# First sixteen modulation blocks as two-column products on TensorE, with the first two projection weight tiles loaded among them

## The chip, the cores and the metric
One Trainium2 chip; the program runs on one core. The metric is the device time of one execution in microseconds, lower is better. Before the change the three runs shown gave 3362.2, 3362.8 and 3366.27 us; the median is 3362.8 us.

## What is computed
A two-layer transformer with conditioning: a gated linear attention mixer in layer 0, latent attention in layer 1, each followed by a convolutional feed-forward block. There are 256 context tokens and 1024 latent tokens of width 1024. Each layer's norms are modulated by vectors that come out of the conditioning vectors `c` (for the latent tokens) and `c_ctx` (for the context tokens):

```python
def modulation(cond, w, b):
    m = jax.nn.silu(cond) @ w + b
    return jnp.split(m[..., None, :], N_MOD, axis=-1)
```

The product has 6 x 1024 outputs per layer. Its first 16 blocks of 128 outputs are the shift and the scale of layer 0's first norm, `rmsnorm(x, w) * (1 + sc1) + sh1`, and nothing of that norm's output can be formed without them. The result of the norm, `h`, goes into the mixer's projections, of which the queries and keys (`h @ w_in`, 1024 columns) come first.

## The kernel before
Tokens lie along the free dimension: `x` is 128 partitions x 8 slabs (k, the model dimension) x 1280 tokens. Work is written as stages, each ended by a barrier over all engines; every engine has its own program within a stage, in the order in which the code lists it, and semaphores tie them together. The change touches the first stage only, in `gla_layer` (lines 2114 to 2123). What runs there, engine by engine:

- **SP's queue** (`Modulation.first`, lines 144 to 149): the conditioning vectors broadcast to all partitions (`cond`, 1 MB), the biases, then 16 blocks of modulation weights `adaw_first`, 0.5 MB each. Behind these, from `project` (lines 371 to 377): weight tile 0 of the projection, tile 1, then the later modulation blocks (`adaw_ring`, four slots, opened only when all of `h_lo` is made) with a projection tile before each share of them.
- **ScalarE**: issues the loads of `x` and some constants, applies Silu to `cond` (line 160), squares the 8 slabs of `x` (line 244) with two buffers in turn, then from the sums makes the inverse root (lines 250 to 255), and later `h_hi` (line 260).
- **TensorE**: adds up the squares (lines 303 to 308): for each slab three fp32 matmuls of 256, 512 and 512 columns against a matrix of ones, each of which the trace shows as two records. Then `project` (line 407) with the split weights: tiles 0 and 1 follow `h` slab by slab (`ready`), tiles 2 to 7 come after. Each product of the projection is three passes (high*high, high*low, low*high).
- **VectorE**: 32 dot products (line 131), one for each of 16 blocks and 2 conditioning vectors: a 128x1024 multiply with accumulation into a column of `c.mod`, each followed by a short read of the accumulator. Then `gain` (line 266), then per slab the scaling (line 284) and `h_lo` (line 295). After that, 64 more dot products for blocks 16 to 47 (`Modulation.later`).
- **GpSimd**: splits the low-rank gate weights `wg` (lines 534 and 536), then each projection tile into `w_hi` and `w_lo` (lines 395 and 398); last the first tile of the next stage's weights, `wvr` (lines 589 and 591), which waits for the last of the 64 dot products, because its buffer is that of the `adaw_ring`.

SP may not load projection tile 0 before GpSimd has reached `sem_inc(split, 2)` in `project` (line 389), which in GpSimd's program stands behind the split of `wg`.

Of the kernel before, what the change touches and what calls it, by code (L numbers as in the profile page):

```python
# [111 lines left out]
class Modulation:  # L112
# [18 lines left out]
        return dve.tensor_tensor_reduce(junk, w, self.cond[:, j, :], 1.0, self.bias[:, n:n + 1],  # L131
                                        ALU.mult, ALU.add, self.c.mod[:, n, j:j + 1])

    def first(self, block, x, x_d, cond_d, adab_d, normw_d, ones_d):

        c = self.c
        raw = c.at("adaw_first", 101, [P, self.FIRST, D])
        junk = c.at("adaw_product", 211, [P, 2, D])
        bias_in, cond_in, consts_in, cond_set, mod_set, eps_set = c.sems(
            "adab_in", "cond_in", "consts_in", "cond_set", "mod_set", "eps_set")  # L140
        x_in = [c.sem(f"x_in{k}") for k in range(KD)]
        w_in = [c.sem(f"adaw_in{n}") for n in range(self.FIRST)]

        @block.sync
        def _(sp):
            sp.dma_start(self.cond[:, :, :], cond_d.broadcast_to([P, 2, D])).then_inc(cond_in, 16)
            sp.dma_start(self.bias[:, :], adab_d).then_inc(bias_in, 16)
            for n in range(self.FIRST):
                sp.dma_start(raw[:, n, :], self.adaw_d[n]).then_inc(w_in[n], 16)

        @block.scalar
        def _(act):
            for k in range(KD):
                act.dma_start(x[:, k, :], x_d[:, k, :]).then_inc(x_in[k], 16)
                if k == 0:
                    for dst, src in ((c.ones[:, :], ones_d[0]), (c.normw[:, :, :], normw_d),
                                     (c.ident[:, :], ones_d[1])):
                        act.dma_start(dst, src).then_inc(consts_in, 16)
            act.wait_ge(cond_in, 16)
            act.activation(self.cond[:, :, :], self.cond[:, :, :], ACT.Silu).then_inc(cond_set, 1)  # L160

        @block.vector
        def _(dve):
            dve.memset(c.eps[:, :], EPS).then_inc(eps_set, 1)
            dve.memset(c.q_scale[:, 0:GH], GDK ** -0.5).then_inc(eps_set, 1)
            dve.memset(c.q_scale[:, GH:2 * GH], 1.0).then_inc(eps_set, 1)
            dve.wait_ge(bias_in, 16)
            dve.wait_ge(cond_set, 1)
            for n in range(self.FIRST):
                dve.wait_ge(w_in[n], 16)  # L170
                for j in range(2):
                    if n:
                        dve.wait_ge(mod_set, 2 * n + j - 1)
                    self.dot(dve, raw[:, n, :], n, j, junk[:, j, :]).then_inc(mod_set, 1)
            dve.wait_ge(mod_set, 2 * self.FIRST)
            dve.wait_ge(consts_in, 48)
        return x_in, consts_in, eps_set

    def later(self, block, blocks, conds, slots, kb, junk, tiles, opened=None):

# [27 lines left out]


def normalise(c, block, layer, which, x, h_hi, h_lo, kb, first, seqs, total=None, x_in=None, consts_in=None,  # L210
              eps_set=None):

# [86 lines left out]
    @block.tensor  # L299
    def _(pe):  # L300
        if x_in is not None:
            pe.wait_ge(consts_in, 48)
            for k in range(KD):
                pe.wait_ge(squared, k + 1)
                for t, m in groups:
                    mm = pe.matmul(c.psf[:, pad + t - first:pad + t - first + m], c.ones[:, :],
                                   wide[:, k % 2, t:t + m], start=(k == 0), stop=(k == KD - 1))
                mm.then_inc(added, 1)
            return
        if summing:  # L310
            pe.wait_ge(added, KD)
        for t, m in groups:
            mm = pe.matmul(c.psf[:, pad + t - first:pad + t - first + m], c.ones[:, :], total[:, t:t + m],
                           start=True, stop=True)
        mm.then_inc(summed, 1)
# [4 lines left out]
def weight_tiles(c, kb, kt):  # L320
    return (c.at("w_raw", kb, [P, 2, kt, P]), c.at("w_hi", kb + kt, [P, 2, kt, P], F32R),
            c.at("w_lo", kb + 2 * kt, [P, 2, kt, P], F32R))
# [23 lines left out]
    return raw, w_hi, w_lo  # L346


def project(c, block, w_d, tiles, kt, x_hi, x_lo, groups, kb, evacuate, on="scalar", beside=None,
            squares=None, ready=None, tokens=None, load_more=None, placed=None, spill=None):  # L350

# [17 lines left out]
    @block.sync  # L369
    def _(sp):  # L370
        if load_more is not None:
            for m in range(tiles):
                sp.wait_ge(split, m + 1)
                sp.dma_start(raw[:, m % 2, :, :], w_d[m]).then_inc(w_in[m % 2], 16)
                if m:
                    load_more(sp, m - 1)
            load_more(sp, tiles - 1)
            return
        with sp.Fori(have, tiles // 2, 1) as i:
            for s in range(2):  # L380
# [21 lines left out]
    def _(pe):  # L402
# [7 lines left out]

        if ready is not None:
            pe.wait_ge(split, 4)
            for k in range(kt):
                pe.wait_ge(ready, k + 1)
                for s in range(2):
                    for t, m in groups:
                        mm = product(s, k, 3 * s * BANK + pad + t - groups[0][0], t, m)
                    if k == kt - 1:
                        mm.then_inc(done, 1)
# [1682 lines left out]
def gla_layer(c, a, x0):  # L2102
    h_hi = c.at("h0_hi", 101, [P, KD, T], F32R)
    h_lo = c.at("h0_lo", 141, [P, KD, T], F32R)
    qk = c.at("qk", 21, [P, 2 * GH, T])
    g1 = c.at("g1", 213, [64, T])


    def keep(act, m, ps):
        return act.activation(qk[:, bass.ds(m, 1), :], ps.unsqueeze(1), ACT.Copy,  # L2110
                              scale=c.q_scale[:, bass.ds(m, 1)])
    modulate = Modulation(c, a["adaw"])
    with c.stage() as block:
        x_in, consts_in, eps_set = modulate.first(block, x0, a["xT"], a["cond"], a["adab"], a["normw"], a["eye"])
        low_rank = low_rank_weights(c, block, a["wg1"], 85)
        ready = normalise(c, block, 0, 0, x0, h_hi, h_lo, 181, 0, BOTH_SEQ, None, x_in, consts_in, eps_set)
        load_more, modulated = modulate.later(block, range(16, 48), lambda n: (0, 1), 4, 181,
                                              c.psf[:, 6 * BANK:8 * BANK], 2 * GH, (ready, KD))
        psum_read, split = project(c, block, a["wqk"], 2 * GH, KD, h_hi, h_lo, ALL, 61, keep, ready=ready,
                                   load_more=load_more)  # L2120
        gla_low_rank(c, block, low_rank, h_hi, h_lo, g1, psum_read)
        weights = first_value_weights(c, block, a["wvr"], split, modulated)
    gates = ScanGates(c)
    gla_values(c, a["wvr"], a["vr"], h_hi, h_lo, modulate, weights, gates, g1, a["w2"], a["tree"])
    v = c.at("v", 71, [P, NT, D])
    o = c.at("o", 111, [P, NT, D])
    gla_scan(c, qk, v, o, g1, gates, a["mask"], a["w2"], a["vr"])
    y_hi = c.at("y_hi", 21, [P, KD, T], F32R)
    y_lo = c.at("y_lo", 61, [P, KD, T], F32R)
    resid = c.at("resid", 141, [P, KD, T])  # L2130
    with c.stage() as block:
        tokens = gla_finish(c, block, o, y_hi, y_lo, a["gnorm"], a["vr"])
# [754 lines left out]
def lay_out(i):  # L2887
# [4 lines left out]
    a["xT"] = np.ascontiguousarray(tokens.reshape(T, KD, P).transpose(2, 1, 0))  # L2892
    a["cond"] = np.ascontiguousarray(np.stack([i["c"][0], i["c_ctx"]])[None])
    a["adaw"] = np.ascontiguousarray(np.concatenate([i["ada_w"][n].T for n in range(2)]).reshape(96, P, D))
    a["adab"] = columns(i["ada_b"].reshape(-1))
    norms = np.stack([i["norm_mix_w"][0], i["norm_ffn_w"][0], i["norm_mix_w"][1], i["norm_ffn_w"][1]])
    a["normw"] = np.ascontiguousarray(norms.reshape(4, KD, P).transpose(2, 0, 1))
# [62 lines left out]
```

## Time and profile before

| | us |
|---|---|
| median of the runs | 3362.8 |
| the profiled execution | 3362.36 |
| its span in the trace | 3360.6 |
| TensorE busy over the span | 3021.8 (90%) |
| VectorE busy over the span | 2019.3 (60%) |
| `gain` starts (VectorE) | 57.2 |
| last `h_lo` ends (VectorE) | 83.0 |
| last load of the first stage's split ends (GpSimd) | 200.7 |

The span is the time from the first instruction to the last; the 1.8 us between it and the execution's own time lie around it and don't depend on the kernel's inside. The whole-kernel shares say little about a change to the first 60 us, so the profile is read there by stretches. A PE matmul's duration includes its way through the array: consecutive records overlap, and the distance between starts is what one costs in a row of many. PEld is the load of the stationary operand, of which each matmul record has one. [...]

### The profile page before, as it was taken

To read this page: it belongs to the slowest core of one execution; us is meant where nothing else is said; L and a number is where in the kernel's file an instruction comes from. 1 tells how busy PE (TensorE), PEld (TensorE's weight loads), DVE (VectorE), ACT (ScalarE), POOL (GpSimd) and SP (SyncE) were. 2 spreads that over 40 slices of the span, in tenths; PEclk is the share of its full clock that TensorE was granted. 3 is DMA by queue.
4 is the path that set the end of the run, shared out by engine and by line. 5 is a ranking of instruction groups with operands and counts; after the bars stand their busy time and mean duration, and the time that the engine had idled before them with its cause. 6 is when DMAs were issued, how large, how long until landed. Compare 5 with 4: busy or idle time off the path is not lost. (4 is left out here: it accounts for less than half of the span.)

```text
span 3360.6 us, 56763 instructions
## 1 busy us (share of the span) xinstructions
PE 3021.8 (90%) x20258; PEld 2605.9 (78%) x20258; DVE 2019.3 (60%) x2829; ACT 1306.0 (39%) x2156; POOL 1528.1 (45%) x1249
## 2 busy tenths in 40 slices
PE   4999988986959999998998879999998799999999
PEld 3889966665849999998997647777777577777777
DVE  8987057788366555555565346666664565555555
ACT  3011155545044444443333325444442244444433
POOL 1322145552225666664764122221121377777787
PEclk8999999998969999999999969999999899999999
DMA  4558220002312232227322100000003122333724
GB/s 193 200 193 290 84 84 2 2 2 90 134 41 74 86 105 74 92 99 281 108 86 74 70 10 6 6 6 6 6 13 107 51 73 96 104 105 99 288 85 128
DMA packets 111704, 306.97 MB, mean 91 GB/s; under 512 B 12944, under 2 KB 26256, under 8 KB 108176
## 3 DMA queue, kind: packets, MB, share of 16 engines
q1 hardware_dynamic: 92208, 263.92, 23.2%
q10 hardware_dynamic: 19296, 40.26, 3.4%
q8 instruction: 140, 2.29, 0.3%
q14 instruction: 60, 0.49, 0.0%
HBM read 230.41 MB, written 73.73 MB: 91 GB/s over the span
## 5 line engine op out<-in xcount | busy, mean ns | idle before, releaser
L1638 PE MATMUL ps<-x_hi,w_hi 128*128 128x512 f32 (+3 forms) x1848 | 561.9, 343 | 76.4 <-DVE x_lo L1901 44.4
L1638 PE MATMUL ps<-x_hi,w_lo 128*128 128x512 f32 (+3 forms) x1848 | 555.0, 339 | 0.0
L1638 PEld LDWEIGHTS ps<-x_hi,w_hi 128*128 128x128 f32 x1848 | 333.2, 191 | 121.8 <-POOL w_lo L1506 39.9
L1506 POOL TENSOR_TENSOR w_lo<-up_raw,w_hi 128x512 fp32r<-128x512 f32 x176 | 233.8, 1329 | 288.8 <-ACT w_hi L1728 287.1
L1638 PEld LDWEIGHTS ps<-x_hi,w_lo 128*128 128x128 f32 x1848 | 334.5, 191 | 25.0
L2014 DVE TENSOR_TENSOR d_lo<-d_raw,d_hi 128x640 fp32r<-128x640 f32 (+1 forms) x154 | 205.7, 1343 | 217.3 <-ACT d_hi L1811 217.2
L1638 PE MATMUL ps<-x_low,w_hi 128*128 128x512 f32 (+3 forms) x1056 | 327.8, 337 | 0.0
L1557 POOL TENSOR_TENSOR dw_lo<-dn_a,dw_hi 128x512 fp32r<-128x512 f32 x154 | 220.0, 1430 | 162.5 <-ACT dw_hi L1808 162.4
L1655 PE MATMUL ps<-d_hi,dw_hi 128*128 128x320 f32 (+1 forms) x924 | 265.3, 341 | 25.4 <-DVE d_lo L2014 11.8
L843 POOL TENSOR_TENSOR k_decayed<-decay,qk 128x256 f32<-128x256 f32 (+1 forms) x240 | 194.1, 837 | 191.5 <-ACT decay L1008 191.5
L1655 PE MATMUL ps<-d_lo,dw_hi 128*128 128x320 f32 (+1 forms) x924 | 262.6, 339 | 0.0
L1655 PE MATMUL ps<-d_hi,dw_lo 128*128 128x320 f32 (+1 forms) x924 | 262.2, 338 | 0.0
L131 DVE CUSTOM_DVE_ANT_0 ps<-adaw_ring,cond,adab 128x1024 f32<-128x1024 f32 x128 | 205.0, 1602 | 50.6 <-DMA adaw_ring<-in_adaw 40.0
L1638 PE MATMUL ps<-x_lo,w_hi 128*128 128x320 f32 (+3 forms) x792 | 227.9, 342 | 0.0
L1506 POOL TENSOR_TENSOR w_lo<-w_sum,w_hi 128x512 fp32r<-128x512 f32 x132 | 173.7, 1316 | 106.8 <-ACT w_hi L1728 99.2
L1638 PEld LDWEIGHTS ps<-x_low,w_hi 128*128 128x128 f32 x1056 | 195.7, 190 | 13.0
L1808 ACT ACTIVATE dw_hi<-dn_a 128x512 fp32r (+1 forms) x154 | 97.2, 631 | 273.8 <-PE ps L1655 253.6
L1974 DVE SCALAR_TENSOR_TENSOR conv<-ps,conv_w,conv 128x1023 f32<-128x1023 f32 (+1 forms) x132 | 130.1, 1013 | 121.5 <-ACT conv L1735 121.5
L1655 PEld LDWEIGHTS ps<-d_hi,dw_hi 128*128 128x128 f32 x924 | 161.9, 189 | 47.1 <-issue 17.3
L2737 DVE TENSOR_TENSOR pt_lo<-ps,pt_hi 128x512 fp32r<-128x512 f32 (+1 forms) x192 | 114.6, 597 | 129.1 <-ACT pt_hi L2635 128.6
L395 POOL TENSOR_SCALAR w_hi<-w_raw 128x1024 fp32r<-128x1024 f32 x26 | 33.0, 1268 | 339.1 <-PE ps L407 213.2
L672 PE MATMUL ps<-wvr_hi,h_hi 128*128 128x256 f32 x640 | 182.6, 285 | 4.7 <-ACTq L701 4.7
(291 smaller groups left out, 7990.9 us busy)
## 6 DMA issues: line engine op xcount, KB each, us to landing
up_raw<-in_up SPq DMA_DIRECT2D x88, 512.0 KB, 4.1
adaw_ring<-in_adaw SPq DMA_DIRECT2D x80, 512.0 KB, 4.2
d_raw<-blocks SPq DMA_DIRECT2D x77, 320.0 KB, 2.9
d_raw<-blocks SPq DMA_DIRECT2D x77, 256.0 KB, 2.7
dn_a<-in_dn SPq DMA_DIRECT2D x16, 1024.0 KB, 6.9
blocks<-t SPq DMA_DIRECT2D x44, 320.0 KB, 4.4
blocks<-t SPq DMA_DIRECT2D x44, 256.0 KB, 4.0
vr<-vr_out ACTq DMA_DIRECT2D x80, 128.0 KB, 3.2
```

The costliest lines, as they stand in the source:

```text
L131: return dve.tensor_tensor_reduce(junk, w, self.cond[:, j, :], 1.0, self.bias[:, n:n + 1], ALU.mult, ALU.add, self.c.mod[:, n, j:j + 1])
L395: pool.tensor_scalar(w_hi[:, s, :, :], raw[:, s, :, :], 1.0, 1.0, ALU.mult, ALU.mult).then_inc(hi_set, 1)
L672: mm = pe.matmul(c.ps[:, u % RING, 0:W], a[:, k, t * P:(t + 1) * P], b[:, s, k, :], start=(k == 0 and a is h_hi and b is w_hi), stop=(k == ...
L843: pool.tensor_tensor(kd[u % 2][:, lo * P:hi * P].rearrange("p (b t) -> p b t", t=P), e[:, u % 2, (LEVEL + lo) * P:(LEVEL + hi) * P].rearra ...
L1506: pool.tensor_tensor(w_lo[ring][:, :, :], source, w_hi[ring][:, :, :].bitcast(F32), ALU.subtract).then_inc(w_split, 1)
L1557: pool.tensor_tensor(dw_lo[w][:, :], part(sources[q], k), dw_hi[w][:, :].bitcast(F32), ALU.subtract).then_inc(dw_split, 1)
L1638: mm = pe.matmul(c.psf[:, place[pos] + at:place[pos] + at + m], a[:, k, :], b[:, k, at:at + m], start=(k == 0 and a is w_hi[ring] and b is ...
L1655: mm = pe.matmul(c.psf[:, home(q, m) + at:home(q, m) + at + size], a[:, m * P:(m + 1) * P], b[:, at:at + size], start=(at_first and q not ...
L1808: act.activation(dw_hi[w][:, :], sources[q][:, bass.ds(k * BANK, BANK)], ACT.Copy).then_inc(dw_hi_set, 1)
L1974: dve.scalar_tensor_tensor(y[:, half, a + 1:b], u(half)[:, a:b - 1], cw[:, bass.ds(f * 8 + half * 4, 1)], y[:, half, a + 1:b], ALU.mult, A ...
L2014: dve.tensor_tensor(d_lo[ring][:, :], d_raw[ring][:, :], d_hi[ring][:, :].bitcast(F32), ALU.subtract).then_inc(d_split, 1)
L2737: dve.tensor_tensor(pt_lo[:, k0:k0 + w, at], c.psf[:, T_PS[n]:T_PS[n] + w * P].rearrange("p (k t) -> p k t", t=P), pt_hi[:, k0:k0 + w, at] ...
```

## The change
`Modulation.first` no longer computes the 16 blocks on VectorE. The weights are laid out on the host so that a block is 8 stationary tiles of 128x128 (`adaw_first`), and the two conditioning vectors come also as a small column array (8 KB, `column`), on which ScalarE applies Silu first. TensorE multiplies: for each block 8 accumulating fp32 matmuls of two columns, into one PSUM bank. `normalise` gets a callback, `between`, that puts two blocks behind the sums of each slab. VectorE then adds the biases to all 32 columns in one instruction. The loads of projection tiles 0 and 1 move into the row of modulation loads, behind blocks 9 and 11, and `split_placed` has GpSimd split them; `project` starts with these two placed (`have` is 1), and loads only tiles 2 to 7. The SP order of the later loads is as before, with one more wait for the placed split. Silu of the broadcast `cond` stays, since the later dot products use it.

```diff
-            for n in range(self.FIRST):
-                sp.dma_start(raw[:, n, :], self.adaw_d[n]).then_inc(w_in[n], 16)
+            for n in range(self.FIRST):
+                sp.dma_start(raw[:, n, :, :], first_d[n]).then_inc(w_in[n], 16)
+                if n in (9, 11):
+                    s = (n - 9) // 2
+                    sp.dma_start(w_raw[:, s, :, :], wqk_d[s]).then_inc(qk_in[s], 16)
...
+            act.wait_ge(column_in, 16)
+            act.activation(column[:, :, :], column[:, :, :], ACT.Silu).then_inc(column_set, 1)
             act.wait_ge(cond_in, 16)
-            act.activation(self.cond[:, :, :], self.cond[:, :, :], ACT.Silu).then_inc(cond_set, 1)
+            act.activation(self.cond[:, :, :], self.cond[:, :, :], ACT.Silu)
...
-            dve.wait_ge(cond_set, 1)
-            for n in range(self.FIRST):
-                dve.wait_ge(w_in[n], 16)
-                for j in range(2):
-                    if n:
-                        dve.wait_ge(mod_set, 2 * n + j - 1)
-                    self.dot(dve, raw[:, n, :], n, j, junk[:, j, :]).then_inc(mod_set, 1)
-            dve.wait_ge(mod_set, 2 * self.FIRST)
+            dve.wait_ge(multiplied, self.FIRST)
+            dve.tensor_tensor(c.mod[:, 0:self.FIRST, :], sums,
+                              self.bias[:, 0:self.FIRST].unsqueeze(2).broadcast_to([P, self.FIRST, 2]), ALU.add
+                              ).then_inc(mod_set, 1)
+            dve.wait_ge(mod_set, 1)
...
+        def multiply(pe, k):
+
+            if k == 0:
+                pe.wait_ge(column_set, 1)
+            for n in range(2 * k, 2 * k + 2):
+                pe.wait_ge(w_in[n], 16)
+                for q in range(KD):
+                    mm = pe.matmul(sums[:, n, :], raw[:, n, q, :], column[:, q, :], start=(q == 0),
+                                   stop=(q == KD - 1))
+                mm.then_inc(multiplied, 1)
...
@@ in normalise, behind the sums of slab k
                 mm.then_inc(added, 1)
+                between(pe, k)
...
+def split_placed(c, block, tiles, w_in):
...
+    @block.gpsimd
+    def _(pool):
+        for s in range(2):
+            pool.wait_ge(w_in[s], 16)
+            pool.tensor_scalar(w_hi[:, s, :, :], raw[:, s, :, :], 1.0, 1.0, ALU.mult, ALU.mult
+                               ).then_inc(hi_set, 1)
+            pool.wait_ge(hi_set, s + 1)
+            pool.tensor_tensor(w_lo[:, s, :, :], raw[:, s, :, :], w_hi[:, s, :, :].bitcast(F32),
+                               ALU.subtract).then_inc(split, 1)
...
@@ in project, SP's program
             for m in range(tiles):
-                sp.wait_ge(split, m + 1)
-                sp.dma_start(raw[:, m % 2, :, :], w_d[m]).then_inc(w_in[m % 2], 16)
+                if m >= 2 * have:
+                    if placed_split is not None:
+                        sp.wait_ge(placed_split, 2)
+                    sp.wait_ge(split, m + 1)
+                    sp.dma_start(raw[:, m % 2, :, :], w_d[m]).then_inc(w_in[m % 2], 16)
...
@@ in project, TensorE's program
             pe.wait_ge(split, 4)
+            if placed_split is not None:
+                pe.wait_ge(placed_split, 2)
```

## Rows read from the trace of the kernel before

**Rows 1.** Stretches of the first stage: us, each engine's busy time (instructions), PEclk, DMA share, GB/s
```profile
12.70:16.90 4.20, 4.08 (x6) 2.16 (x7) 4.20 (x9) 1.27 (x1) 0.00 (x0) 1.00 1.02 421
16.90:31.70 14.80, 13.87 (x37) 6.40 (x35) 14.08 (x23) 7.29 (x6) 0.00 (x0) 1.00 1.02 420
31.70:57.20 25.50, 2.42 (x6) 1.06 (x6) 25.25 (x33) 2.99 (x4) 12.48 (x6) 0.61 0.40 162
57.20:68.00 10.80, 5.52 (x16) 4.65 (x17) 10.68 (x15) 6.23 (x8) 0.00 (x0) 0.51 0.00 0
```

**Rows 2.** VectorE's groups, 9 to 57.1 us: line, operation, shapes, count | busy us, mean ns | idle
```profile
L131 DVE CUSTOM_DVE_ANT_0 adaw_product<-adaw_first,cond,adab 128x1024 f32<-128x1024 f32 x32 | 45.9, 1500 | 10.0 <-ACT cond L160 9.3 <-DMA adaw_first<-in_adaw 0.6
L131 DVE DVE_READ_ACCUMULATOR2_ANT mod<- 128x1 f32 x32 | 2.6, 82 | 0.0
```

**Rows 3.** VectorE in order of time around `gain`: start us, us, engine, line, operation
```profile
56.85 0.08 DVE L131 DVE_READ_ACCUMULATOR2_ANT mod<- 128x1 f32 x1
57.18 0.18 DVE L266 SCALAR_TENSOR_TENSOR gain<-mod,normw 128x16 f32<-128x16 f32 x1 [0.25 <-DVE mod L131]
57.48 0.48 DVE L284 SCALAR_TENSOR_TENSOR wide<-x,gain,rstd 128x256 f32<-128x256 f32 x1
```

**Rows 4.** TensorE in order of time, 12 to 36 us
```profile
12.82 13.24 PE L306 MATMUL ps<-wide,ones 128*128 128x256 f32 x30 [12.82 <-ACT wide L244]
...
29.25 2.42 PE L306 MATMUL ps<-wide,ones 128*128 128x256 f32 x6 [0.37 <-ACT wide L244]
32.09 2.42 PE L306 MATMUL ps<-wide,ones 128*128 128x256 f32 x6 [0.42 <-ACT wide L244]
```

**Rows 5.** SP's queue in order of time, to 90 us
```profile
1.68 22.32 SPq L149 DMA_DIRECT2D adaw_first<-in_adaw  x16
33.57 0.80 SPq L374 DMA_DIRECT2D w_raw<-in_wqk  x2
83.03 1.75 SPq L195 DMA_DIRECT2D adaw_ring<-in_adaw  x4
84.83 0.72 SPq L374 DMA_DIRECT2D w_raw<-in_wqk  x1
```

**Rows 6.** VectorE in order of time, from `h_lo`'s end
```profile
81.72 1.28 DVE L295 SCALAR_TENSOR_TENSOR h_lo<-wide,mod,h_hi 128x1024 fp32r<-128x1024 f32 x1
87.01 1.29 DVE L131 CUSTOM_DVE_ANT_0 ps<-adaw_ring,cond,adab 128x1024 f32<-128x1024 f32 x1 [4.00 <-DMA adaw_ring<-in_adaw]
```

**Rows 7.** VectorE's groups, 83 to 200 us
```profile
L131 DVE CUSTOM_DVE_ANT_0 ps<-adaw_ring,cond,adab 128x1024 f32<-128x1024 f32 x64 | 97.3, 1521 | 10.0 <-DMA adaw_ring<-in_adaw 4.0 <-DVE mod L131 0.5
```

**Rows 8.** GpSimd in order of time at the end of the stage
```profile
194.21 1.91 POOL L589 TENSOR_SCALAR wvr_hi<-wvr_raw 128x2048 fp32r<-128x2048 f32 x1 [26.16 <-DVE mod L131]
196.20 4.54 POOL L591 TENSOR_TENSOR wvr_lo<-wvr_raw,wvr_hi 128x2048 fp32r<-128x2048 f32 x1
```

**Rows 9.** Waits, 83 to 205 us: who waited for whom, us in total, times, longest
```profile
PE ps L407 <- POOL w_lo L398: 3.9, 1, 3.9
```

**Rows 10.** Stretches with L2472 (attention's fp32 matmuls of one column) alone: PE busy, PEld busy, PEclk
```profile
1965.00:1969.00 4.00, 1.87 (x8) 1.78 (x8) 0.50 0.00 0
2053.00:2058.00 5.00, 1.05 (x8) 0.97 (x8) 1.00 0.00 2
```

**Rows 11.** All of L2472: duration ns min/median/max, first and last start, shapes
```profile
L2472 PEld LDWEIGHTS ps<-ones,q_sq x128: 186/192/338, 1966.1 to 2485.9; 128*128 128x128 f32 x128
L2472 PE MATMUL ps<-ones,q_sq x128: 250/250/373, 1966.1 to 2485.9; 128*128 128x1 f32 x128
```

**Rows 12.** TensorE in order of time in the scan
```profile
501.02 0.38 PE L893 MATMUL ps<-q_decayed,k_decayed 128*32 128x32 f32 x22
```

**Rows 13.** ScalarE in order of time, the first 13 us
```profile
6.89 1.28 ACT L160 ACT_TABLE_LOAD   x1 [6.89 <-issue]
7.72 0.33 ACTq L529 DMA_DIRECT2D wg<-in_wg  x1
8.19 1.91 ACT L160 ACTIVATE cond<-cond 128x2048 f32<-128x2048 f32 x1
10.12 1.28 ACT L238 ACT_TABLE_LOAD   x1
11.41 1.27 ACT L244 ACTIVATE wide<-x 128x1280 f32<-128x1280 f32 x1
```

**Rows 14.** ScalarE in order of time, the inverse root
```profile
34.54 1.33 ACT L250 ACTIVATE total<-ps,eps 128x1280 f32<-128x1280 f32 x1 [2.51 <-PE ps L306]
35.90 0.42 ACT L254 ACTIVATE rstd<-total 128x256 f32<-128x256 f32 x1
36.22 1.01 ACT L255 ACTIVATE ps<-total 128x1024 f32<-128x1024 f32 x1
```

**Rows 15.** GpSimd in order of time, 30 to 60 us
```profile
33.57 2.11 POOL L536 TENSOR_TENSOR wg_lo<-wg,wg_hi 128x512 fp32r<-128x512 f32 x1
41.35 1.14 POOL L395 TENSOR_SCALAR w_hi<-w_raw 128x1024 fp32r<-128x1024 f32 x1 [5.67 <-DMA w_raw<-in_wqk]
42.58 3.19 POOL L398 TENSOR_TENSOR w_lo<-w_raw,w_hi 128x1024 fp32r<-128x1024 f32 x1
...
47.83 3.19 POOL L398 TENSOR_TENSOR w_lo<-w_raw,w_hi 128x1024 fp32r<-128x1024 f32 x1
```

**Rows 16.** TensorE's first projection matmul, in order of time
```profile
62.48 0.55 PE L407 MATMUL ps<-h_hi,w_hi 128*128 128x256 f32 x1 [27.98 <-DVE h_lo L295]
```

More of the change, by code:

```diff
@@ L132, in dot, with first @@
                                         ALU.mult, ALU.add, self.c.mod[:, n, j:j + 1])
-    def first(self, block, x, x_d, cond_d, adab_d, normw_d, ones_d):
+    def first(self, block, x, x_d, cond_d, adab_d, normw_d, ones_d, first_d, column_d, wqk_d, w_raw):
         c = self.c
[L137 to L140, printed above, removed]
+        raw = c.at("adaw_first", 101, [P, self.FIRST, KD, P])
+        column = c.at("cond_column", 211, [P, KD, 2])
+        bias_in, cond_in, column_in, consts_in, column_set, multiplied, mod_set, eps_set = c.sems(
+            "adab_in", "cond_in", "column_in", "consts_in", "column_set", "mod_multiplied", "mod_set", "eps_set")
         x_in = [c.sem(f"x_in{k}") for k in range(KD)]
         w_in = [c.sem(f"adaw_in{n}") for n in range(self.FIRST)]
+        qk_in = [c.sem(f"wqk_in{s}") for s in range(2)]
+        sums = c.psf[:, 4 * BANK:4 * BANK + 2 * self.FIRST].rearrange("p (n j) -> p n j", j=2)
         @block.sync
         def _(sp):
+            sp.dma_start(column[:, :, :], column_d).then_inc(column_in, 16)
             sp.dma_start(self.cond[:, :, :], cond_d.broadcast_to([P, 2, D])).then_inc(cond_in, 16)
@@ L167, in _ @@
             dve.wait_ge(bias_in, 16)
-            dve.wait_ge(cond_set, 1)
-            for n in range(self.FIRST):
-                dve.wait_ge(w_in[n], 16)
-                for j in range(2):
-                    if n:
-                        dve.wait_ge(mod_set, 2 * n + j - 1)
-                    self.dot(dve, raw[:, n, :], n, j, junk[:, j, :]).then_inc(mod_set, 1)
-            dve.wait_ge(mod_set, 2 * self.FIRST)
-            dve.wait_ge(consts_in, 48)
-        return x_in, consts_in, eps_set
+            dve.wait_ge(multiplied, self.FIRST)
[3 more added lines that the diff above has]
+            dve.wait_ge(mod_set, 1)
+            dve.wait_ge(consts_in, 48)
+        def multiply(pe, k):
[7 more added lines that the diff above has]
+                mm.then_inc(multiplied, 1)
+        return x_in, consts_in, eps_set, multiply, qk_in
     def later(self, block, blocks, conds, slots, kb, junk, tiles, opened=None):
@@ L210, in normalise @@
 def normalise(c, block, layer, which, x, h_hi, h_lo, kb, first, seqs, total=None, x_in=None, consts_in=None,
-              eps_set=None):
+              eps_set=None, between=None):
     nc = c.nc
@@ L346, in place_weights @@
     return raw, w_hi, w_lo
+def split_placed(c, block, tiles, w_in):
+    raw, w_hi, w_lo = tiles
+    hi_set, split = c.sems("placed_hi_set", "placed_split")
+    @block.gpsimd
[7 more added lines that the diff above has]
+                               ALU.subtract).then_inc(split, 1)
+    return split
 def project(c, block, w_d, tiles, kt, x_hi, x_lo, groups, kb, evacuate, on="scalar", beside=None,
-            squares=None, ready=None, tokens=None, load_more=None, placed=None, spill=None):
+            squares=None, ready=None, tokens=None, load_more=None, placed=None, spill=None, placed_split=None):
     raw, w_hi, w_lo = placed or weight_tiles(c, kb, kt)
@@ L2113, in gla_layer @@
     with c.stage() as block:
-        x_in, consts_in, eps_set = modulate.first(block, x0, a["xT"], a["cond"], a["adab"], a["normw"], a["eye"])
+        placed = weight_tiles(c, 61, KD)
+        x_in, consts_in, eps_set, multiply, qk_in = modulate.first(
+            block, x0, a["xT"], a["cond"], a["adab"], a["normw"], a["eye"], a["adaw_first"], a["column"], a["wqk"],
+            placed[0])
         low_rank = low_rank_weights(c, block, a["wg1"], 85)
-        ready = normalise(c, block, 0, 0, x0, h_hi, h_lo, 181, 0, BOTH_SEQ, None, x_in, consts_in, eps_set)
+        placed_split = split_placed(c, block, placed, qk_in)
+        ready = normalise(c, block, 0, 0, x0, h_hi, h_lo, 181, 0, BOTH_SEQ, None, x_in, consts_in, eps_set, multiply)
         load_more, modulated = modulate.later(block, range(16, 48), lambda n: (0, 1), 4, 181,
@@ L2119, in gla_layer @@
         psum_read, split = project(c, block, a["wqk"], 2 * GH, KD, h_hi, h_lo, ALL, 61, keep, ready=ready,
-                                   load_more=load_more)
+                                   load_more=load_more, placed=placed, placed_split=placed_split)
         gla_low_rank(c, block, low_rank, h_hi, h_lo, g1, psum_read)
@@ L2894, in lay_out @@
     a["adaw"] = np.ascontiguousarray(np.concatenate([i["ada_w"][n].T for n in range(2)]).reshape(96, P, D))
+    a["adaw_first"] = tiles_of(i["ada_w"][0][:, :Modulation.FIRST * P], P)
+    a["column"] = np.ascontiguousarray(
+        np.stack([i["c"][0], i["c_ctx"]]).reshape(2, KD, P).transpose(2, 1, 0))
     a["adab"] = columns(i["ada_b"].reshape(-1))
```

## Prediction

> **What bounds the kernel now.** The change touches the first stage only, so I read the stretches of that stage first, then each engine's order of time, then the waits at the stage's end, to see whether a shift at its start reaches the end. From 12.7 to 57.2 us VectorE is busy nearly throughout (43.5 of 44.5 us), while TensorE has work until about 34.5 us and then none until 62.5 [rows 1, 4, 16]. That VectorE work is the 32 dot products: 45.9 us busy for the large part, and 2.6 us for the reads of the accumulator [rows 2]. The last read starts at 56.85, `gain` at 57.18, the first scaling at 57.48 [rows 3]. The inverse root that the scaling also needs had been there since 37.2 [rows 14], so the dot products alone set when `gain` starts.
>
> What follows hangs on `gain` as one chain. `h_lo` of the last slab ends at 83.0; SP opens the ring of later blocks at 83.03, and the first of 64 dot products starts at 87.01 [rows 5, 6]. These fill VectorE until 194 (97.3 us in 107) [rows 7]; GpSimd had waited 26.2 us for the last of them when it split the next stage's weights from 194.21 to 200.74, and the stage closes behind it [rows 8]. TensorE isn't on this chain: it waited once, 3.9 us, for projection tile 2 [rows 9]. So a shift d of `gain` moves the stage's end by d, and everything behind the barrier with it. The whole question is when `gain` starts.
>
> **What is removed.** The 32 dot products and their reads go from VectorE; they occupied it from 10.24 to 56.93, with GpSimd's split of tiles 0 and 1 alongside from 41.35 to 51.0 [rows 2, 15]. If nothing took their place, `gain` would wait for the last modulation block and the inverse root.
>
> **What is moved.** The same bytes are loaded in another order. DMA runs at 420 GB/s until the loads are through [rows 1], which is 1.25 us for a block of 0.5 MB. Before, tile 0 had landed by 41.35, since GpSimd starts on it then [rows 15], with the last modulation block one such step ahead, at 40.1. Now two tiles stand before that block: 40.1 + 2 x 1.25 = 42.6 us. The column array is 8 KB at the head of SP's queue, and its issue delays the rest by some 0.4 us (16 issues filled 22.3 us only because the queue was full [rows 5]). On GpSimd tiles 0 and 1 are now split after `wg` (done at 35.7), by 35.7 + 2 x (1.14 + 3.19) = 44.4 us, against 51.0 before [rows 15]. TensorE needs them about 5.3 us after `gain` (57.18 to 62.48) [rows 3, 16], so this step isn't late in any case below, and it wasn't before: worth nothing by itself. What covers it is the products; without them it would be due at about 49 us. Later SP loads keep their order: the first of them is still behind the ring's opening, and the added wait is long fulfilled there.
>
> ScalarE does a Silu of 16 columns more before that of `cond`. The rows have 1.91 us for 2048 columns [rows 13]; for 16 I bound it between 0.1 and 0.5 us and take 0.4 with the later landing of `cond`. The first square, and so TensorE's first sum, moves from 12.8 to 13.2.
>
> **What is added: the products.** 16 blocks x 8 fp32 matmuls of two columns are 128 matmuls, which show as two records each, 256 records with 256 loads of a 128x128 stationary tile. This stage has none like it, but attention has at L2472: one column, 128x128 fp32 stationary, a new one each time [rows 11]. Eight records take 1.05 us where the granted clock is 1.00 and 1.87 us where it is 0.50 [rows 10]; less the last record's own duration (0.250, 0.373) [rows 11] and over seven gaps, that is 0.114 and 0.214 us per record. The second column adds nothing I can tell. So the 256 records cost TensorE 29.2 us at the full clock and 54.8 us at half, and they don't lie beside other TensorE work: they stand in order with the sums.
>
> A slab's sums take 2.42 us at the full clock [rows 4], of which about 0.2 overlaps the next record; in a row I count 2.2. The first slab took 4.1 of the 4.2 us ahead of the second's, although no lower clock is on record there [rows 1]: that is the price at half clock, say 4.1. So one slab with its two blocks (32 records) costs:
> - at the full clock 2.2 + 32 x 0.114 = 5.85 us,
> - at half 4.1 + 32 x 0.214 = 10.95 us.
>
> All eight at full, the first sum excepted: 1.9 + 8 x 5.85 = 48.7 us, so the products end at 13.2 + 48.7 = 61.9. All at half: 13.2 + 87.6 = 100.8. Either is later than the loads (42.6) and later than the dot products were (56.9). Squares don't limit this: the loads of `x` are through by 31, and ScalarE needs 1.27 us per slab. Behind the last product come the bias addition and its semaphore; from the 0.18 us of `gain` and the 0.25 us before it [rows 3] I take 0.6 us to the start of `gain`.
>
> **Which clock.** Before, the sums stood alone and 2.4 us of long matmuls came every 2.8 us [rows 4]; the clock stayed at 1.00. It fell behind them, averaged 0.61 over 31.7 to 57.2 and 0.51 to 68, when the projection had already run for five us [rows 1]. Now each slab has 2.2 us of long matmuls and then at least 3.7 us in which the array streams 64 columns in all. TensorE's sequencer is not idle there, but the array is nearly so; the rows of L2472 can't decide, since each group is only 1 to 2 us long [rows 10]. I judge that loads of stationary tiles don't hold the clock: it falls in the products, comes back in or behind the sums, and falls again. Then each slab is a mix. With everything half and half, (5.85 + 10.95) / 2 = 8.4 us; with sums always at half and the products at the mean, 4.1 + 5.25 = 9.35; I take 8.9. The products end at 13.2 + 8 x 8.9 = 84.4, `gain` starts at 85.0, and d = 85.0 - 57.2 = +27.8 us.
>
> [...]
>
> **Sum.** The profiled execution took 3362.36 us, 0.4 below the median: 3362.4 + 27.8 = 3390.2; with the median as the base 3390.6. I say 3390.5.
>
> **Rivals.**
> 1. *The clock holds.* If loading stationary tiles counts as work, all but the first sum runs at 1.00: `gain` at 62.5, d = +5.3 us, 3367.7. The first slab and the 0.6 us are uncertain by some 2 us either way: 3365.5 to 3370. For it: TensorE never stops between 13 and 62 us. Against it: 64 columns in 3.7 us. Most of this case lies within 0.2% (6.7 us).
> 2. *The loads hide* (the faster side). If the load of a stationary tile runs under earlier records, as PEld does under the long matmuls, a product costs its columns only. 22 records of 32 columns took 0.38 us in the scan [rows 12], 0.017 each; at that price the products cost 4.4 us in all, TensorE keeps up with the loads, and the last block at 43.0 plus 0.3 and 0.6 sets `gain` at 43.9: d = -13.3, 3349. It decides from the point where a record costs under 0.09 us: then the products end before 56.9. Against it: those records load 32 columns into parts of the array, while the full tile at L2472 shows 0.114 in every group at 1.00 I looked at. [...]
> 3. *Half clock throughout.* The sums are too short to bring the clock back: products end at 100.8, `gain` at 101.4, d = +44.2, 3406.6. For it: the first slab ran at half before, and 4 us of sums between 6.9 us of products are little. Against: the clock was back by the second slab.
>
> That the change does something other than it says I exclude: the products are in plain sight in the code, and only their order of arrival could be different.
>
> **How the numbers follow.** Mixed clock 0.56, clock holds 0.28, half throughout 0.09, hidden loads 0.07. A measurement of this kernel can tell about 0.2%, 6.7 us. Of the second case I count 0.05 beyond that bound. Faster 0.07, within 0.23, slower 0.70. The mixed case's own range is 3380 (slab 7.5 us) to 3402 (slab 10.3 us). The range for 8 in 10 reaches from rival 1's lower end to the top of that: 3365 to 3402; it leaves out hidden loads and most of the half-clock case.
>
> **What the changed profile would show.** L131 gone before `gain`; in its place a group of 256 PE records with two columns, busy about the whole time between the sums. Their distance: 0.114 at 1.00, 0.214 at 0.50; a value under 0.09 at full clock proves rival 2. The stretches from 17 to the products' end: PEclk near 0.5 to 0.8 for my forecast, 1.00 for rival 1, 0.50 for rival 3. VectorE idle from 1 us to `gain`, waiting for TensorE and not for a load. `gain` at 85, or 62.5, 43.9, 101.4. From `gain` to the last `h_lo` 25.8 us as before, and the ring's opening right behind. I am wrong altogether if `gain` shifts and the stage's end doesn't, or if TensorE waits for modulation blocks.

## The result and the profile after

The changed kernel takes 3389.82 us (median of 4 runs, 3384.53 to 3393.02) against 3364.53 us for the kernel before (median of 4); the ratio is 1.0075, 95% interval 1.0059 to 1.0091. It is slower by 25.3 us. The profiled execution took 3390.06 us, its span 3388.3, 27.7 us more than before. The forecast was 3390.5.

The stretches of the changed kernel's first stage, in the columns of [rows 1]: us, busy time of TensorE, its weight loads, VectorE, ScalarE and GpSimd, granted clock (PEclk, as a share of TensorE's full clock), DMA share, GB/s.

```profile
12.70:17.40 4.70, 4.37 (x6) 2.19 (x7) 0.00 (x0) 1.34 (x2) 0.00 (x0) 1.00 1.01 419
17.40:50.00 32.60, 32.60 (x151) 25.80 (x150) 0.00 (x0) 5.08 (x4) 8.65 (x6) 0.84 0.76 311
50.00:83.20 33.20, 33.09 (x150) 25.36 (x148) 0.00 (x0) 5.20 (x5) 0.00 (x0) 0.65 0.00 0
83.20:94.00 10.80, 5.04 (x15) 4.30 (x16) 10.41 (x16) 5.76 (x8) 0.00 (x0) 0.50 0.00 0
```

TensorE is now busy without a gap from 17.4 to 83.1 us (65.69 us), where VectorE does nothing at all. TensorE in order of time (start us, us, line, operation, count):

```profile
13.03 4.61 PE L323 MATMUL ps<-wide,ones 128*128 128x256 f32 x6 [13.03 <-ACT wide L261]
17.43 6.83 PE L190 MATMUL ps<-cond_column,adaw_first 128*128 128x2 f32 x32
24.11 4.62 PE L323 MATMUL ps<-wide,ones 128*128 128x256 f32 x6
28.52 4.08 PE L190 MATMUL ps<-cond_column,adaw_first 128*128 128x2 f32 x32
...
60.27 3.79 PE L190 MATMUL ps<-cond_column,adaw_first 128*128 128x2 f32 x32
...
71.86 4.61 PE L323 MATMUL ps<-wide,ones 128*128 128x256 f32 x6
76.27 6.83 PE L190 MATMUL ps<-cond_column,adaw_first 128*128 128x2 f32 x32
```

Two things are to be seen. The sums of a slab (x6) now take 3.9 to 4.6 us each, where they took 2.42 [rows 4]; and 32 records of the products take 3.8 us in some groups and 6.83 in others. The groups left out lie between these. The first two slabs show one more thing, about the profile itself:

```profile
17.40:24.10 6.70, 6.70 (x33) 6.67 (x32) 0.00 (x0) 1.27 (x1) 0.00 (x0) 1.00 1.02 423
```

The granted clock on record is 1.00 here, yet the 32 records from 17.43 took 6.83 us, as long as those from 76.27, where it is 0.50. So a granted clock of 1.00 at the head of this trace is not to be trusted, and the 0.84 of the second stretch is too high (experiment 2 has 0.66 there, with as many records); the lengths of the groups say what the clock was.

VectorE in order of time, the counterpart of [rows 3]:

```profile
83.21 0.19 DVE L177 TENSOR_TENSOR mod<-ps,adab 128x32 f32<-128x32 f32 x1 [82.26 <-PE ps L190]
83.65 0.18 DVE L283 SCALAR_TENSOR_TENSOR gain<-mod,normw 128x16 f32<-128x16 f32 x1 [0.25 <-DVE mod L177]
83.95 0.48 DVE L301 SCALAR_TENSOR_TENSOR wide<-x,gain,rstd 128x256 f32<-128x256 f32 x1
```

It waited 82.26 us for TensorE's products. `gain` starts at 83.65 instead of 57.18: +26.5 us. Behind it hardly anything changed its length. SP's queue, then GpSimd at the stage's end, against [rows 5, 8]:

```profile
109.51 1.75 SPq L212 DMA_DIRECT2D adaw_ring<-in_adaw  x4
```

```profile
220.44 1.92 POOL L629 TENSOR_SCALAR wvr_hi<-wvr_raw 128x2048 fp32r<-128x2048 f32 x1 [26.16 <-DVE mod L131]
222.44 4.54 POOL L631 TENSOR_TENSOR wvr_lo<-wvr_raw,wvr_hi 128x2048 fp32r<-128x2048 f32 x1
```

The ring opens at 109.51 (83.03 before, +26.5) and the last split ends at 226.98 (200.74 before, +26.2). The shift arrives nearly whole at the end of the stage. The span grew by 27.7 us, so another 1.5 us of this one execution lie behind the stage and aren't traced to a cause.

### The profile page after: what moved, and what is told of

It reads as the page before. It is cut to its first block and busy times, and to the rows that moved or that the text cites. A ratio compares the mean times of both kernels' runs of the same rounds, so it can differ in the third digit from the quotient of the medians.

```text
span 3388.3 us, 57202 instructions
## 1 busy us (share of the span) xinstructions
PE 3071.5 (91%) x20514; PEld 2649.5 (78%) x20514; DVE 1973.7 (58%) x2766; ACT 1305.8 (39%) x2157; POOL 1523.4 (45%) x1249
## 5 line engine op out<-in xcount | busy, mean ns | idle before, releaser
L1695 PEld LDWEIGHTS ps<-d_hi,dw_hi 128*128 128x128 f32 x924 | 162.2, 190 | 47.9 <-issue 17.5
```

The lines of the kernel that those rows point to most:

```text
L1695: mm = pe.matmul(c.psf[:, home(q, m) + at:home(q, m) + at + size], a[:, m * P:(m + 1) * P], b[:, at:at + size], start=(at_first and q not ...
```

## Experiments

The theory, a reading of the changed profile: what a product costs TensorE is the load of its stationary tile, whatever it streams, and with two streamed columns such loads don't hold the clock, so that both products and sums run in part at half clock (32 records of the products take 3.79 to 6.83 us, a slab's sums 3.91 to 4.62 against 2.42, and PEclk is 0.65 over 50.00 to 83.20). Experiment 1 measures both halves of it, with 3.68 us a group and a clock of 1.00 at 64 columns; experiment 3 measures the second, with 0.50 over 42.80 us of such loads alone. Each ratio below is to the kernel before, timed on the same chip as the experiment.

**1. The same records with 64 streamed columns (`e1_wide64`).** The stationary tiles, their order and everything else stay.

```diff
+        W = 64
-        sums = c.psf[:, 4 * BANK:4 * BANK + 2 * self.FIRST].rearrange("p (n j) -> p n j", j=2)
+        sums = c.psf[:, 4 * BANK:4 * BANK + W * self.FIRST].rearrange("p (n r j) -> p n r j", r=W // 2, j=2)
...
-                    mm = pe.matmul(sums[:, n, :], raw[:, n, q, :], column[:, q, :], start=(q == 0),
+                    mm = pe.matmul(sums[:, n, :, :], raw[:, n, q, :],
+                                   column[:, q, :].unsqueeze(1).broadcast_to([P, W // 2, 2]), start=(q == 0),
```

> The changed kernel with the two conditioning columns repeated 32 times, so that each record of a product streams 64 columns instead of 2; same loads of stationary tiles, same order. Theory (loading stationary tiles doesn't hold the clock, streaming columns does): granted clock 1.00 from the second slab on, records 0.112 to 0.12 us apart, since the columns pass while the next tile is loaded; products end at about 62, gain at 62.5 instead of 83.65, some 21 us less than the changed kernel, +2 to +7 us against before. Rival A (the records are dear at any clock and more columns make them dearer, 0.053 us each): gain at 85 or later. Rival B (the clock falls because of the mix of two kinds of work, whatever the columns): gain at 84, PEclk 0.5 to 0.8 as in the changed kernel.

Measured: 3369.58 us, ratio 1.0017 (1.0007 to 1.0026), +5.7 us against before; 32 times the streamed columns made the changed kernel 20 us faster. Stretches of this kernel:

```profile
17.00:50.00 33.00, 33.00 (x225) 27.65 (x225) 0.00 (x0) 7.57 (x6) 8.66 (x6) 1.00 0.76 312
50.00:60.30 10.30, 10.30 (x73) 8.60 (x71) 0.00 (x0) 2.66 (x3) 0.00 (x0) 1.00 0.00 0
```

and TensorE and VectorE in order of time:

```profile
16.75 3.68 PE L191 MATMUL ps<-cond_column,adaw_first 128*128 128x64 f32 x32
20.26 2.37 PE L325 MATMUL ps<-wide,ones 128*128 128x256 f32 x6
...
56.80 3.68 PE L191 MATMUL ps<-cond_column,adaw_first 128*128 128x64 f32 x32
```

```profile
61.04 0.18 DVE L285 SCALAR_TENSOR_TENSOR gain<-mod,normw 128x16 f32<-128x16 f32 x1 [0.25 <-DVE mod L178]
```

The clock is 1.00 throughout, each group of products takes 3.68 us and each slab's sums behind the first 2.37, and `gain` starts at 61.04. Rival A fell: a group with 64 columns takes no longer than the shortest with two (3.79 us). Its 0.053 us for the 62 columns more is the sums' price, an estimate from 2.2 us for two records of each of 1280 columns [rows 4], and would have made 1.7 us a group. So the extra columns pass beside the loads: from 50.00 to 60.30 TensorE is busy for 10.30 us and its weight loads for 8.60 in the same 10.30. Rival B fell too: the two kinds of work alternate here as well, at 1.00. Of the 5.7 us, 3.9 are the later `gain`; the rest isn't traced to a cause and is within what the interval leaves open.

**2. 16 streamed columns (`e2_wide16`).** The same edit with `W = 16`.

> The same with 16 columns instead of 64. Theory: 16 columns are still little beside the load, so the clock still falls in the products: gain at 80 to 86, the time that of the changed kernel within 5 us. If any width above two is enough (a rival: two-column matmuls are treated apart), gain at 62.5 and the time of the 64-column kernel.

Measured: 3390.05 us, ratio 1.0068 (1.0052 to 1.0085). Its stretches:

```profile
17.00:50.00 33.00, 33.00 (x151) 25.67 (x150) 0.00 (x0) 5.08 (x4) 8.67 (x6) 0.66 0.76 313
50.00:83.20 33.20, 33.10 (x150) 25.29 (x148) 0.00 (x0) 5.20 (x5) 0.00 (x0) 0.65 0.00 0
```

`gain` started at 83.66, as with two columns. So it isn't something peculiar to matmuls of two columns: of three kernels with the same instructions in the same order, the one that streams 64 columns keeps the clock (1.00 over 50.00 to 60.30), and those with 16 and 2 lose it alike (0.65 and 0.65 over 50.00 to 83.20).

**3. All products behind all sums (`e3_behind_sums`).**

```diff
                 mm.then_inc(added, 1)
-                between(pe, k)
+            for k in range(KD):
+                between(pe, k)
```

> The changed kernel with all sixteen blocks' products behind the eighth slab's sums, none between. Sums as in the kernel before: at 1.00 from the second slab, done by 35. Theory: then 256 records without long matmuls among them, the first few at 0.112 us and all the rest at 0.214: they end at 34.7 + 52 to 54.8 = 87 to 89.5, gain at 87.5 to 90, +31 us against before, PEclk 0.50 from about 40. Rival (the slowness comes from changing between sums and products, not from the clock): 34.7 + 28.7 = 63.4, gain at 64, +7 us.

Measured: 3392.12 us, ratio 1.0082 (1.0065 to 1.0099). Its stretches:

```profile
17.00:32.80 15.80, 15.60 (x43) 7.96 (x42) 0.00 (x0) 7.62 (x6) 1.46 (x2) 1.00 1.02 420
32.80:40.00 7.20, 7.20 (x57) 7.10 (x55) 0.00 (x0) 2.66 (x3) 6.40 (x5) 0.86 1.03 419
40.00:82.80 42.80, 42.80 (x202) 42.80 (x201) 0.00 (x0) 0.00 (x0) 0.81 (x1) 0.50 0.04 16
```

From 40 us on there are only products, TensorE's weight loads are busy for every one of 42.80 us, and the clock stays at 0.50: 42.80 / 202 = 0.212 us a record. This is the cleanest showing here that loads of stationary tiles, with two streamed columns each, don't hold the clock. `gain` came at 83.48, 4 us earlier than the low end I had expected: the first product starts at 32.90, not 34.7, and some 57 records, not a few, ran in the 7.20 us in which the clock was still 0.86 in the mean. So changing between the two kinds of work, which the rival made the cause, is not it: `gain` comes at the same time with and without. Interleaved, the sums lose what the products keep: the sums are busy for 34.5 us and the products for 38.1 in the changed kernel, against 19.9 and 50.0 here.

**4. The moved loads alone (`e4_loads_only`).** The 32 dot products on VectorE as before, the projection tiles loaded and split as in the change.

```diff
-                for q in range(KD):
-                    mm = pe.matmul(sums[:, n, :], raw[:, n, q, :], column[:, q, :], start=(q == 0),
-                                   stop=(q == KD - 1))
...
+            for n in range(self.FIRST):
+                dve.wait_ge(w_in[n], 16)
...
+                    self.dot(dve, raw[:, n, :], n, j, junk[:, j, :]).then_inc(mod_set, 1)
```

> Only the other half of the change: projection tiles 0 and 1 loaded behind blocks 9 and 11 and split early, with the 32 dot products on VectorE as before. Theory: this half is worth nothing; the dot products set gain, GpSimd's split lies beside them as before, only some microseconds earlier: gain at 56 to 59, the time before within 2 us. Rival (the two loads hold up the last modulation blocks, and part of the loss is theirs): dot products wait for loads, gain later by up to 2.5 us.

Measured: 3364.72 us, ratio 1.0001 (0.9992 to 1.0011), `gain` at 57.40. No difference shows, as expected.

**5. The products alone (`e5_products_only`).** The products on TensorE, the projection tiles loaded and split as before.

```diff
-                if n in (9, 11):
-                    s = (n - 9) // 2
-                    sp.dma_start(w_raw[:, s, :, :], wqk_d[s]).then_inc(qk_in[s], 16)
...
-        placed_split = split_placed(c, block, placed, qk_in)
```

> The changed kernel with the projection tiles loaded and split as in the kernel before: the products on TensorE alone. Theory: the products set gain, wherever the two tiles are loaded: gain at 80 to 86, the time within 5 us of the changed kernel's. The split ends by 46 to 51, 30 us before TensorE needs it. Rival (the placed loads cost part of the loss or earn part of it back): a time more than 5 us from the changed kernel's.

Measured: 3392.35 us, ratio 1.0077 (1.0062 to 1.0092), within 5 us of the changed kernel's 3389.82, and the two ranges overlap. But the split didn't end by 51. GpSimd and VectorE in order of time:

```profile
81.65 1.05 POOL L430 TENSOR_SCALAR w_hi<-w_raw 128x1024 fp32r<-128x1024 f32 x1 [47.98 <-PEq L438]
82.78 2.34 POOL L433 TENSOR_TENSOR w_lo<-w_raw,w_hi 128x1024 fp32r<-128x1024 f32 x1
```

```profile
84.12 1.03 DVE L280 SCALAR_TENSOR_TENSOR gain<-mod,normw 128x16 f32<-128x16 f32 x1 [0.25 <-DVE mod L174]
85.27 1.13 DVE L298 SCALAR_TENSOR_TENSOR wide<-x,gain,rstd 128x256 f32<-128x256 f32 x1
```

GpSimd waited 48 us for TensorE's sequencer: `project` lets GpSimd split only after TensorE has counted `done` up by two, and that instruction stands behind the products in TensorE's program. The split then lies beside the scaling and stretches it (`gain` 1.03 us instead of 0.18), and the ring opens at 112.38, 28.3 us behind `gain` instead of 25.8. So beside the products the moved loads earn some 2.4 us of that stretch in these two traces; the timed ratios, 1.0077 and 1.0075, don't tell the two kernels apart.

**6 to 8. The blocks shared.** Blocks 5, 7, 9, 11, 13 and 15 on TensorE, behind the sums of slabs 5, 6 and 7; the other ten on VectorE.

```diff
+        on_pe = [5, 7, 9, 11, 13, 15]
+        on_dve = [n for n in range(self.FIRST) if n not in on_pe]
...
-            for n in range(2 * k, 2 * k + 2):
+            for n in {5: (5,), 6: (7,), 7: (9, 11, 13, 15)}.get(k, ()):
```

With 64 streamed columns and the loads as in the change (`e6_shared`):

> The blocks shared between the engines: blocks 5, 7, 9, 11, 13 and 15 as products on TensorE (64 streamed columns, behind the sums of slabs 5, 6 and 7), the other ten as 20 dot products on VectorE; loads as in the changed kernel. Theory: TensorE's share is 96 x 0.112 = 10.8 us besides sums that end at 33, VectorE's 20 x 1.2 = 24 us from 10.3; neither is the bound any more, the last block's landing at 42.6 is. Products of it end at 44.4, gain at 45 to 47: 10 to 12 us less than before (-0.3 to -0.36%). Rival (dot products stretched to 3.3 us by GpSimd's split, which lies at 35 to 45): gain up to 4 us later, 49 to 51, 6 to 8 us less than before. Rival (something behind gain gives the time back: the split or the projection comes late): gain at 46 and yet the time of before.

Measured: 3354.88 us, ratio 0.9973 (0.9964 to 0.9982), some 10 us less than before. `gain` came at 48.63, between the theory's 45 to 47 and the rival's 49 to 51. The stretching that the rival names is there: dot products took up to 3.35 us beside GpSimd's split, and the last ended at 47.9. TensorE wasn't ahead of them either; its products ended at 48.2, and VectorE waited the last 0.26 us for them:

```profile
35.76 3.68 PE L208 MATMUL ps<-cond_column,adaw_first 128*128 128x64 f32 x32
41.08 7.09 PE L208 MATMUL ps<-cond_column,adaw_first 128*128 128x64 f32 x32 [1.64 <-DMA adaw_first<-in_adaw_first]
```

```profile
36.00:39.40 3.40, 3.40 (x31) 3.31 (x30) 2.19 (x4) 2.62 (x3) 3.32 (x2) 1.00 1.02 413
39.40:41.08 1.68, 0.04 (x1) 0.00 (x0) 1.25 (x1) 0.00 (x0) 1.68 (x2) 0.87 1.04 424
41.08:48.17 7.09, 7.09 (x32) 6.90 (x32) 6.87 (x8) 0.00 (x0) 4.49 (x2) 0.50 0.09 36
```

The clock fell in the wait of 1.64 us for a load (0.87 in the mean of that stretch, after 1.00), and the last two blocks, 7.09 us of products with 64 columns, ran at 0.50 to their end. So such products kept a clock that was up, here (1.00 over 36.00 to 39.40) and in experiment 1, but didn't bring it back within 7.09 us.

With the projection tiles behind all blocks, as before the change (`e7_shared_loads_before`: the edit of experiment 5 on top):

> The same sharing, with the projection tiles loaded as in the kernel before, behind all modulation blocks. Theory: the last block lands at 40.1, gain at 42.5 to 44.5, but GpSimd's split now lies at 41 to 51 beside the scaling of h, which it stretches as it stretched the dot products (1.28 to 3.35 us): the last h_lo at 25.8 us behind gain plus up to 5. So between 2 us faster and 4 us slower than with the loads moved. This says what the moved loads are worth once the dot products are out of the way. If the stretching doesn't reach the scaling: 2.5 us faster.

Measured: 3352.93 us, ratio 0.9966 (0.9956 to 0.9977), 2 us less than the last, with overlapping intervals. TensorE finds its loads landed and the clock stays at 1.00 for all 7.25 us of its last four blocks; `gain` is early, at 43.46, and the split takes part of that back:

```profile
35.74 7.25 PE L205 MATMUL ps<-cond_column,adaw_first 128*128 128x64 f32 x64
43.46 2.38 POOL L452 TENSOR_TENSOR w_lo<-w_raw,w_hi 128x1024 fp32r<-128x1024 f32 x1
43.46 0.17 DVE L299 SCALAR_TENSOR_TENSOR gain<-mod,normw 128x16 f32<-128x16 f32 x1 [0.25 <-DVE mod L192]
43.76 2.36 DVE L317 SCALAR_TENSOR_TENSOR wide<-x,gain,rstd 128x256 f32<-128x256 f32 x1
...
47.23 2.50 DVE L317 SCALAR_TENSOR_TENSOR wide<-x,gain,rstd 128x256 f32<-128x256 f32 x1
```

A scaling of 256 columns takes 0.48 us where GpSimd is quiet [rows 3] and 2.36 beside its split; GpSimd's own `w_lo` takes 2.38 there, no longer than with VectorE idle (2.34 from 34.72 us in the changed kernel). The ring opens at 73.22, 29.8 us behind `gain`.

With two columns instead of 64 and the loads as in the change (`e8_shared_two`):

> The sharing of the first of these with two-column products instead of 64 streamed columns. Theory: six blocks are 96 records; behind the last sums the clock falls once more, so the last three or four blocks run at 0.214 us a record, 3.4 us a block instead of 1.8, against landings 1.25 to 2.5 us apart: TensorE falls behind the loads by 2 to 5 us, gain at 47 to 51. If the clock played no part here: the same time as with 64 columns.

Measured: 3355.04 us, ratio 0.9975 (0.9965 to 0.9985), `gain` at 48.83: no difference from 64 columns. `gain` lies in the range that I expected, but I had not expected that the 64-column kernel would lose the clock too and that VectorE would be equally late. So the pair says nothing about what the clock is worth here. VectorE waited only 0.2 to 0.3 us for TensorE in either, which is the most that a held clock could have earned in them.

**9. Shared, with the projection tiles behind blocks 3 and 5 (`e9_shared_early`),** split by GpSimd ahead of the gate weights, and 128 streamed columns.

```diff
-                if n in (9, 11):
-                    s = (n - 9) // 2
+                if n in (3, 5):
+                    s = (n - 3) // 2
...
-        low_rank = low_rank_weights(c, block, a["wg1"], 85)
         placed_split = split_placed(c, block, placed, qk_in)
+        low_rank = low_rank_weights(c, block, a["wg1"], 85)
```

> The shared kernel with the two projection tiles loaded behind blocks 3 and 5, and GpSimd splitting them ahead of the gate weights, so that its work lies at 20 to 35 us, where VectorE has dot products to spare time for (it waited 8 us for loads) and the scaling of h is not yet there; 128 streamed columns per record instead of 64. Theory: the last block still lands at 42.6, and now nothing stretches VectorE after 35: products end at 44.5 if the clock holds, at 46.5 if it falls in the waits between landings; gain at 45 to 47, last h_lo 25.8 us behind it, at 71 to 73: 10 to 12.5 us less than before, 0 to 3 less than the better of the two shared kernels. Records of 128 streamed columns stay 0.112 us apart if the columns still fit beside the load of the next tile. Rival: the bound is the last landing with all that follows in either case, and GpSimd's position is worth nothing: the time of the other shared kernels within 1 us. Rival: the dot products stretched at 20 to 35 us make VectorE late for its last block: gain at 48 or later.

Measured: 3351.11 us, ratio 0.9961 (0.9947 to 0.9974): 12.7 us less than before and 38.7 less than the changed kernel. From experiment 7 (12.1 us less than its own before) it can't be told apart by the times, so the rival by which GpSimd's place is worth nothing isn't excluded. TensorE, VectorE and GpSimd in order of time:

```profile
40.81 2.05 PE L208 MATMUL ps<-cond_column,adaw_first 128*128 128x128 f32 x16 [0.82 <-DMA adaw_first<-in_adaw_first]
43.24 2.05 PE L208 MATMUL ps<-cond_column,adaw_first 128*128 128x128 f32 x16 [0.38 <-DMA adaw_first<-in_adaw_first]
```

```profile
44.56 1.27 DVE L131 CUSTOM_DVE_ANT_0 adaw_product<-adaw_first,cond,adab 128x1024 f32<-128x1024 f32 x1
45.77 0.16 DVE L195 TENSOR_TENSOR mod<-ps,adab 128x12 f32<-128x12 f32 x1
46.19 0.17 DVE L302 SCALAR_TENSOR_TENSOR gain<-mod,normw 128x16 f32<-128x16 f32 x1 [0.26 <-DVE mod L195]
```

```profile
34.20 2.11 POOL L595 TENSOR_TENSOR wg_lo<-wg,wg_hi 128x512 fp32r<-128x512 f32 x1
```

TensorE's last products wait for their loads, 0.82 and 0.38 us, with the clock at 1.00 all the same (over 39.99 to 40.81 and 40.81 to 45.30), and end at 45.3. VectorE's last dot product ends at 45.8, so the rival with a late VectorE (`gain` at 48 or later) didn't come, though its dot products were stretched to 2.74 us beside the split. GpSimd has been done since 36.3. `gain` starts at 46.19, and the ring opens at 72.04, 25.85 us behind it; in experiment 7 it was 73.22. Which of the two edits (the place of the loads, the 128 columns) did how much wasn't separated, nor whether the clock held for the width or for the shorter waits (0.82 us against 1.64 in experiment 6). 128 columns are nearly free: 32 records in a row take 3.73 us, 3.68 with 64 columns, and sixteen 1.95 to 2.05 against 1.89.

## Why the prediction was right, and where it wasn't

- **One chain behind `gain`:** right. +26.5 us at `gain`, +26.5 at the ring's opening, +26.2 at the end of the last split; the median moved by 25.3. That 3389.82 lies so near the forecast 3390.5 is in part luck: I had a shift of 27.8, 2.5 us too much, on a base of 3362.4 to 3362.8, which was timed at 3364.53 with the change.
- **Price of a record, 0.114 us at full and 0.214 at half clock, from attention's one-column matmuls:** right. Experiment 1 has 3.68 us for 32 records at 1.00 (0.11 each), experiment 3 has 0.212 at 0.50.
- **Loads of stationary tiles don't hold the clock:** right where a record streams 2 or 16 columns, and shown by experiments 1 to 3: 0.65 over 50.00 to 83.20 us with 2 and with 16 columns, 1.00 over 50.00 to 60.30 with 64, and 0.50 over 40.00 to 82.80 with products of two columns alone, where the weight loads are busy for all of the 42.80 us. The alternation of the mix is in the changed kernel's rows, 3.79 to 6.83 us for the same 32 records, and no wait of TensorE's made it: TensorE was busy for 65.69 of the 65.80 us from 17.40 to 83.20. That the array is nearly idle in the products, and that the groups of L2472 are too short to decide, was my estimate; the runs show the clock beside the columns streamed, not what grants it.
- **8.9 us a slab:** the mix was argued between two bounds, not derived, and that it lands so near is luck too. The rows give (83.10 - 13.03) / 8 = 8.76. The sums ran nearly always at half, as in my upper bound: from start to start the sums took 3.75 to 4.41 us, the products 3.66 to 4.19 except in the first and the last slab (6.68 and 6.83). A slab's sums at half clock cost 4.41, not the 4.1 that I took. The 0.6 us from the last product to `gain` were 0.55, and the products ended at 83.1 against 84.4.
- **Rival 1 (the clock holds), `gain` at 62.5:** it didn't come, but experiment 1 brings it about, with `gain` at 61.04, +3.9 us there and +5.7 in the time. Even with the clock held the change loses: 256 records and the sums together are longer than the 32 dot products were.
- **Rival 2 (hidden loads):** fell. The row of L2472 was the right one to price by: a record costs 0.11 us here (3.68 us for 32 at 1.00, experiment 1), each with a new tile of 128x128, and not the 0.017 of the scan's 128x32 records [rows 12].
- **Rival 3 (half throughout), `gain` at 101.4:** its sum charged half clock to the sums too. Experiment 3, where the products do run at half almost throughout, ends at 83.5, since the sums then keep the full clock: 1.00 over 17.00 to 32.80, and 19.9 us busy in all against 34.5 in the changed kernel.
- **The column array:** its issue took 0.39 us, its Silu 0.21 (0.4 in the prediction), and TensorE's first sum moved from 12.82 to 13.03, not to 13.2. That SP's other issues were stretched by a full queue was my reading of their lengths, 0.42 us the shortest and 7.15 the longest in the kernel before, with DMA busy for 0.97 to 1.02 of the time; no run tests it.
- **The moved loads, "worth nothing by itself":** right (experiment 4). The step behind it missed a wait. What covers the split, I wrote, is the products, and before experiment 5 I expected it in the old place to end by 46 to 51 whatever TensorE does; but it needs TensorE's count of `done`, which stands behind the products, and experiment 5 finds it starting at 81.65. In the prediction's list of who waits for whom this was absent. It changed no number of the forecast, since the changed kernel goes round it by `split_placed`. I also priced the split by rows taken beside VectorE's dot products: in the changed kernel, with VectorE idle, `w_lo` took 2.34 in place of 3.19, and the split ended at 42.3 instead of 44.4.

## What to carry to other kernels

Before moving dot products to TensorE, count the stationary tiles, not the columns: each fp32 tile of 128x128 cost two records of 0.11 us at full clock, whether 2 or 64 columns were streamed (16 records in 1.84 us with two, experiment 8, and in 1.89 with 64, experiment 6, both at 1.00), and that is 1.8 us for a block that took VectorE 2.4 to 3. The idle engine could take a share of this work with profit, not all of it: with six of sixteen blocks on TensorE, the loads and both engines ended nearly together (in experiment 9 TensorE's last block began when its load was there, at 43.2 us, and ended at 45.3, VectorE's dot products at 45.8). And when an instruction moves ahead of others in an engine's program, look for the counts further down that other engines wait for.

## What was unexpected about the hardware

Streaming 32 times as many columns made the kernel 20 us faster: the extra columns cost no time beside the load of the next tile (3.68 us a group against 3.79 at the least) and brought TensorE's clock from a mean of 0.65 (50 to 83 us) to 1.00. But once the clock had fallen in a wait of 1.64 us, products with 64 columns ran at 0.50 for 7.09 us on end (experiment 6). TensorE's weight loads can be busy 42.80 us out of 42.80 with the clock at 0.50 all that time (experiment 3). GpSimd's split and VectorE's operations stretch each other: beside dot products both can (a dot product from 1.28 to 3.35 us, `w_lo` from 2.34 to 3.19, experiment 6 against the changed kernel), beside the scaling only VectorE's (256 columns from 0.48 to 2.36, `w_lo` at 2.35 to 2.40, experiments 5 and 7).
